# Attention and mLSTM parts of a decoder layer moved to other steps of the projection loop

### What is the reference?

```python
z = x @ w_in                      # q_a, k_a, v_a, indexer, q_m, k_m, v_m, o_m, gates
# sparse attention, 8 heads of 64: an indexer scores all causal keys, each query keeps the top 128
score = sum_h w_idx[h] * relu(q_idx[h] . k_idx * 32 ** -0.5)
idx = top_k(where(causal, score, NEG_BIG), 128)
s = q_a . k_a[idx] / 8 - slope[h] * (t - idx);  y_a = softmax(s) @ v_a[idx]
# mLSTM, 4 heads of 128: causal convolution of 4 taps and silu on q_m, k_m, then matrix memory
q_m, k_m = split(silu(conv4(concat(q_m, k_m))))
h = num / max(|den|, exp(-m))     # num, den: decayed, causal (q_m k_m^T) times v_m, summed
y_m = sigmoid(o_m) * groupnorm(h) * gn_w
x = LN(alpha * x + concat(y_a, y_m) @ w_out)
x = LN(alpha * x + hierarchical_moe(x))        # 4 groups of 8 experts, top 2 of one group
out = x + sigmoid(x @ w_ple_gate) * (p @ w_ple_proj)
```

### What was edited?

Six tables take the place of the fixed positions inside a group. They give the global step at which each part of each head or group is done: `ATTEND` the first of the six attention steps of a group, the others the parts of each mLSTM head. Attention starts at 12, 18, 24 and 30, before at 6, 14, 22 and 30. The mLSTM parts:

| part | before | after |
|---|---|---|
| decay row spread over partitions, and add (head 0's add is in the top-key rounds) | 3, 11, 19, 27 | 5, 13, 19, 27 |
| exponential of the decay | 4, 12, 20, 28 | 5, 13, 20, 28 |
| convolutions q, k (head 0's are in the top-key rounds) | 11+12, 19+20, 27+28 | 12+13, 19+20, 27+28 |
| tanh of the convolutions | 4+5, 12+13, 20+21, 28+29 | 6+7, 12+13, 19+20, 27+28 |
| q k products and weights, two steps from | 6, 14, 22, 30 | 10, 15, 22, 30 |
| numerator | 8, 16, 24, 32 | 12, 17, 24, 32 |
| copy of the hidden state | 9, 17, 25, 33 | 12, 17, 25, 33 |
| output part on VectorE | 10, 18, 26, end | 14, 18, 26, end |

Within a step the order changes too: VectorE now does add and convolutions, then the weights, then attention, then the output part. Before, attention of the group before came ahead of add and convolutions.

```diff
--- before.py
+++ after.py
@@ -314,6 +314,14 @@
 
         def wide(m):
             return m[:, RING * PW:6 * PW]
+
+
+
+        ATTEND = [12, 18, 24, 30]
+        BROADCAST, DECAY_EXP, DECAY_MASK = [5, 13, 19, 27], [5, 13, 20, 28], [5, 13, 20, 28]
+        CONV = [[None, 12, 19, 27], [None, 13, 20, 28]]
+        TANH = [[6, 12, 19, 27], [7, 13, 20, 28]]
+        HEAD_QK, HEAD_NUM, HEAD_HIDDEN, HEAD_OUT = [10, 15, 22, 30], [12, 17, 24, 32], [12, 17, 25, 33], [14, 18, 26, 34]
 
         GATE_E = 3
         RT_GROUP, RT_SECOND = 7, 24
@@ -551,10 +559,12 @@
                     split(i + RING)
                 if grp is not None and j == 1:
                     split_wide(grp)
-                if grp and j == 2:
-                    power(grp - 1)
-                if j == 4 and grp is not None:
-                    mask_decay(grp)
+                if grp is not None:
+                    for h in range(HM):
+                        if DECAY_MASK[h] == n - SMALL:
+                            mask_decay(h)
+                        if HEAD_OUT[h] == n - SMALL:
+                            power(h)
 
             def split_out(q):
                 pool.wait_ge(s_ohi, q + 1)
@@ -753,18 +763,18 @@
                     softmax(g, 2 * j + 1)
 
             def work(g, j):
-
-                if g < NG:
-                    if j == 4:
-                        lstm_exp(g)
-                    if j in (4, 5):
-                        conv_tanh(g, j - 4)
-                if g and j == 1:
-                    lstm_hidden(g - 1)
-                if g and j < 4:
-                    attention(g - 1, j + 2)
-                if g < NG and j >= 6:
-                    attention(g, j - 6)
+                now = STEPS * g + j
+                for h in range(HM):
+                    if DECAY_EXP[h] == now:
+                        lstm_exp(h)
+                    for c in range(2):
+                        if TANH[c][h] == now:
+                            conv_tanh(h, c)
+                    if HEAD_HIDDEN[h] == now:
+                        lstm_hidden(h)
+                for h in range(NG):
+                    if 0 <= now - ATTEND[h] < 6:
+                        attention(h, now - ATTEND[h])
 
             def round_x(c):
                 act.wait_ge(s_x[c], 16)
@@ -1142,21 +1152,22 @@
                     attn_out(g)
 
             def work(g, j):
-                if g and j < 4:
-                    attention(g - 1, j + 2)
-                if g < NG:
-                    if j == 3 and g:
-                        lstm_add(g)
-                        convolve(g, 0)
-                    if j == 4 and g:
-                        convolve(g, 1)
-                    if j >= 6:
-                        lstm_weight(g, 2 * j - 12)
-                        lstm_weight(g, 2 * j - 11)
-                    if j >= 6:
-                        attention(g, j - 6)
-                if 0 < g < NG and j == 2:
-                    lstm_out(g - 1)
+                now = STEPS * g + j
+                for h in range(HM):
+                    if h and BROADCAST[h] == now:
+                        lstm_add(h)
+                    for c in range(2):
+                        if CONV[c][h] == now:
+                            convolve(h, c)
+                    if 0 <= now - HEAD_QK[h] < 2:
+                        lstm_weight(h, 2 * (now - HEAD_QK[h]))
+                        lstm_weight(h, 2 * (now - HEAD_QK[h]) + 1)
+                for h in range(NG):
+                    if 0 <= now - ATTEND[h] < 6:
+                        attention(h, now - ATTEND[h])
+                for h in range(HM - 1):
+                    if HEAD_OUT[h] == now:
+                        lstm_out(h)
 
             gates()
             index_sum()
@@ -1638,18 +1649,18 @@
                         pv(g, 2 * j - 4 + e)
 
             def work(g, j):
-                if g and j == 0:
-                    lstm_num(g - 1)
-                if g and j < 4:
-                    attention(g - 1, j + 2)
-                if g < NG:
-                    if j == 3:
-                        lstm_broadcast(g)
-                    if j >= 6:
-                        lstm_qk(g, 2 * j - 12)
-                        lstm_qk(g, 2 * j - 11)
-                    if j >= 6:
-                        attention(g, j - 6)
+                now = STEPS * g + j
+                for h in range(HM):
+                    if HEAD_NUM[h] == now:
+                        lstm_num(h)
+                    if BROADCAST[h] == now:
+                        lstm_broadcast(h)
+                    if 0 <= now - HEAD_QK[h] < 2:
+                        lstm_qk(h, 2 * (now - HEAD_QK[h]))
+                        lstm_qk(h, 2 * (now - HEAD_QK[h]) + 1)
+                for h in range(NG):
+                    if 0 <= now - ATTEND[h] < 6:
+                        attention(h, now - ATTEND[h])
 
             for n in range(SMALL):
                 project(n)
```

### What does the profiler show before the change?

How to read it: one execution, slowest core, us unless ns; L and a number is a source line. 1 busy time by engine, 2 the same in 40 slices (tenths; PEclk the granted TensorE clock), 3 DMA queues, 4 the chain that set the end, 5 groups by cost and what they waited for, 6 DMA issues and landing times.

```text
span 769.8 us, 10052 instructions
## 1 busy us (share of the span) xinstructions
PE 657.2 (85%) x3798; PEld 465.2 (60%) x3798; DVE 341.8 (44%) x791; ACT 181.4 (24%) x346; POOL 217.9 (28%) x179
## 2 busy tenths in 40 slices
PE   4998749999999999799627999999999878861897
PEld 3767628787797787688514555555554344351776
DVE  3389994282283274626761112211121111139933
ACT  4265012422423313510210111111111111151230
POOL 6215301620530410641111333333333221133400
PEclk9959769999999999899867999999999999986899
DMA  6402300220120050066394688999999999655002
GB/s 250 150 1 83 138 0 0 76 117 1 56 109 1 1 219 0 2 242 286 125 405 135 239 316 341 418 417 412 415 415 416 415 417 417 270 203 240 1 27 83
DMA packets 30439, 151.21 MB, mean 196 GB/s; under 512 B 7309, under 2 KB 7565, under 8 KB 16433
## 3 DMA queue, kind: packets, MB, share of 16 engines
q1 hardware_dynamic: 23984, 142.08, 46.7%
q0 software_dynamic: 6400, 8.42, 3.1%
HBM read 148.36 MB, written 14.68 MB: 212 GB/s over the span
## 4 chain that ended last, share of the span: by engine, by line
PE 61%; DVE 18%; DMA 9%; SPq 5%; issue 3%; ACT 2%; POOL 1%; POOLq 0%; DVEq 0%; ACTq 0%
PE bank L1788 13%; PE bank L1497 9%; PE bank L1498 9%; PE bank L1499 9%; DMA slots<-in_w_exp_dram 7%; PE bank L1803 7%; SPq L404 4%; DVE raw L996 3%; PE bank L1577 3%; DVE small L992 3%; DVE res L1081 2%; PE bank L1778 2%; PE bank L1586 2%; PE bank L1598 2%; PE bank L1564 2%
## 5 line engine op out<-in xcount | busy, mean ns | idle before, releaser
L1497 PE MATMUL bank<-w_hi,a_hi 128*128 128x512 f32 (+1 forms) x272 | 105.4, 388 | 9.4 <-DVE w_lo L1463 6.3
L1498 PE MATMUL bank<-w_lo,a_hi 128*128 128x512 f32 (+1 forms) x272 | 103.3, 380 | 0.0
L1499 PE MATMUL bank<-w_hi,a_lo 128*128 128x512 f32 (+1 forms) x272 | 102.9, 378 | 0.0
L1426 DVE COPY rows_x<-bank 128x128 f32<-128x128 f32 x40 | 11.7, 292 | 203.7 <-PE bank L1795 105.8
L608 POOL DMA_INDIRECT pair_dram<-rows_x,row_put x40 | 40.5, 1013 | 173.9 <-ACT rows_x L854 173.9
L1788 PE MATMUL bank<-slots,rows_x 128*64 128x256 f32 x640 | 74.1, 381 | 9.3 <-DMA slots<-in_w_exp_dram 9.3
L1788 PE MATMUL bank<-raw,rows_x 128*64 128x256 f32 x640 | 75.2, 386 | 7.9 <-DMA raw<-in_w_exp_dram 6.3
L1497 PE MATMUL bank<-a_hi,w_hi 128*128 128x512 f32 (+1 forms) x176 | 70.9, 403 | 11.3 <-POOL w_lo L518 9.9
L518 POOL TENSOR_TENSOR w_lo<-raw,w_hi 128x1024 fp32r<-128x1024 f32 x19 | 45.2, 2386 | 122.8 <-ACT w_hi L662 122.7
L1788 PEld LDWEIGHTS bank<-slots,rows_x 128*64 128x64 f32 x640 | 46.1, 137 | 43.4 <-issue 18.9
L1788 PEld LDWEIGHTS bank<-raw,rows_x 128*64 128x64 f32 x640 | 46.6, 139 | 41.6 <-issue 17.2
(11 more groups left out here) (236 smaller groups left out, 959.0 us busy)
## 6 DMA issues: line engine op xcount, KB each, us to landing
raw<-in_w_exp_dram SPq DMA_DIRECT2D x48, 1024.0 KB
slots<-in_w_exp_dram SPq DMA_DIRECT2D x48, 1024.0 KB
raw<-in_w_in_dram SPq DMA_DIRECT2D x19, 512.0 KB, 3.8
raw<-in_w_wide_dram SPq DMA_DIRECT2D x4, 1536.0 KB, 6.7
raw<-in_w_out_dram SPq DMA_DIRECT2D x4, 1024.0 KB, 8.0
raw<-pair_dram SPq DMA_DIRECT2D x4, 1024.0 KB, 7.9
res<-in_xT_dram SPq DMA_DIRECT2D x4, 512.0 KB, 6.1
res<-in_x_dram SPq DMA_DIRECT2D x4, 512.0 KB, 5.3
```

The lines of the kernel that those rows point to most:

```text
L1497: t_.matmul(o, lh, rh, start=first, stop=False)
L1498: t_.matmul(o, lh, rl, start=False, stop=False)
L1499: return t_.matmul(o, ll, rh, start=False, stop=last)
```

### How fast was the old version?

| | before |
|---|---|
| median of 3 runs | 770.39 us (770.22 to 771.41) |
| the profiled execution | 771.58 us, span 769.8 us |
| busy share of the span | TensorE 85%, VectorE 44%, GpSimd 28%, ScalarE 24% |
| TensorE busy per 20 us, from 60 to 140 us | 14.75, 16.82, 10.25, 19.81 |
| TensorE busy per 20 us, from 140 to 300 us | 19.19, 19.47, 19.82, 19.19, 19.51, 19.81, 19.19, 20.00 |
| VectorE busy per 20 us, from 60 to 140 us | 19.86, 19.20, 18.99, 5.14 |

### What did the forecast say?

TensorE was taken to bound the kernel where the change acts, outside a hole between 98.5 and 120 us. New waits of +34 us less 16 us for the filled hole gave +18 us: 788 us, range 772 to 800.

### What happened to the run time?

Slower: a run takes 3.9% more time than it did.

| | before | after |
|---|---|---|
| median | 770.49 us | 801.44 us (798.35 to 802.12) |
| ratio, with its 95% interval | | 1.0392 [1.0363, 1.042] |
| the profiled execution, span | 771.58 us, 769.8 us | 798.35 us, 796.6 us |
| TensorE idle, from the first evacuation of the loop to that of step 30 | 22.2 us | 41.3 us |
| lost there to a clock below full, while TensorE was busy | 7.9 us | 16.5 us |

The change made the kernel slower by 31 us by the medians, and by 27 us in the two profiled executions (the one after was the fastest of its four). The last three rows are added up from windows of 4 us: length minus busy time, busy time times (1 - granted clock), busy time times granted clock.

The account below looks back on a forecast made before the run.

Parts of the forecast that it names:

- the direction: Whole kernel: the change makes it slower, chance 0.82; faster 0.15, same 0.03.
- The filled hole: TensorE's idle and half-clock stretch between 98.5 and 120 us: projections of steps 7 to 10 fill it, saving about 16 us.
- The later waits: TensorE behind the hole: waits for VectorE's copies and ScalarE's tanh, sum 35 us, about 1 us there before, so +34 us.
- step 20: TensorE's wait at step 20, for tanh behind a new evacuation, estimated at 3 us.
- Step 15: TensorE's wait at step 15, behind VectorE's output part, estimated at 4.5 us.
- the price of 9.4 us: VectorE's output part, read from 152.89 to 162.27 us before the change and counted as 9.4 us ahead of the copy.
- Step 27: TensorE's wait at step 27: VectorE needs 18 us before the copy ends, TensorE arrives after about 8; 9 us of waiting.
- step 19: TensorE's wait at step 19: VectorE needs 18 us before the copy ends, TensorE arrives after about 8; 10 us of waiting.
- The clock: TensorE behind long waits: the clock may halve for a while; no size given, left to the upper range.

### Why was the prediction wrong: the direction held, the size did not?

**The outcome.** The kernel went from 770.5 to 801.4 us, and with two causes removed the 31 us are gone. With VectorE's attention part put ahead of the mLSTM parts in a step, the changed kernel took 782.0 us, 19.5 us less. With the masks of the struck-out keys written to PSUM, so that VectorE did not wait for GpSimd, it took 790.7 us, 10.7 us less. With both it took 771.2 us (ratio 1.0004 [0.9983, 1.0025]). The main cause is the first: after the change every step has attention work, and TensorE's transposes (of the attention weights) wait for a short copy that stands on VectorE behind up to 17 us of mLSTM work. TensorE's waits for that copy were 3.0 us before and 25.3 us after, the longest 9.78 us.

**The filled hole: right, with some luck in the size.** The prediction said that holding the first group's attention back lets TensorE do later projections while VectorE searches the top keys, worth 16 us. Up to the evacuation of step 11 TensorE's idle time fell from 19.2 to 6.6 us and its lost clock (busy time times what the granted clock lacked of full) from 7.9 to 2.8 us, a gain of 17.7 us. Some 14 us of that are the hole: its 11.20 us wait and the half clock behind it went, and a wait of 2.68 us for ScalarE's evacuation came. The other 3.6 us lie ahead of it and were not forecast: a 6.99 us wait for the first head's decay row went, and one of 3.93 us for GpSimd came.

**The later waits: right in cause, mixed in size.** The prediction priced TensorE's waits behind the hole by what VectorE, or ScalarE's tanh, has to do first. Foreseen were 5.5, 4.5, 10, 3, 9 and 3 us at steps 13, 15, 19, 20, 27 and 28, together 35 us. Measured were 5.03, 0.87, 9.78, 2.38, 4.47 and 3.17 us, 25.7 us; that at step 20 was for ScalarE's softmax, the others for VectorE's copy. Step 15 was mis-sized because the output part took 6.6 us of VectorE's time there (166.01 to 172.56 us) and not 9.4: in the kernel before its first instruction took 1.02 us and its last 2.75, here 0.16 and 0.69. Both of the long ones ended within 0.6 us of a GpSimd subtraction beside them (151.50 to 153.88 and 159.35 to 161.80 us), and here GpSimd made none in that time: the price of 9.4 us held that neighbourhood without saying so. Step 27 was mis-sized for the same reason (6.4 us) and since TensorE came there later, with more of its own work ahead of the transpose. At step 19 the output part took 10.9 us, beside two subtractions, so 10 us was met in part by luck.

**The clock: the term left out of the sum, and the step that failed.** The prediction named half clock after long waits and kept it for the upper range. Behind the hole it cost 13.7 us, where the kernel before lost none. At the 9.78 us wait the granted clock was 0.50 from 212 to 224 us (TensorE worked again from 218.7 us), the lower of the two levels (1.2 of 2.4 GHz), and 0.97 in the next 4 us. After the 11.20 us wait of the kernel before it was 0.50 from 110 to 118 us. With it in the sum, 788 us would have been 802. That this is so near 801.4 is luck in part: 3.0 of the 13.7 us stand behind a wait that was not foreseen, the other misses nearly cancel, and the profiled execution, in which they are measured, was 27 us slower and not 31.

**The wait that was not foreseen.** The prediction took the top-key rounds to end when they did before. They ended 14 us later, at 132.1 instead of 118.0 us, and 10.6 us of that is one place: three VectorE instructions that had taken 0.90 us together took 11.52 us beside GpSimd's subtractions, and TensorE waited 7.05 us at step 11. (Of the rest, 2.5 us are a wait of VectorE for the first head's decay row, which TensorE now spreads two steps later.) The subtractions stood there because TensorE's early projections had freed their buffers early, so the gain of the hole brought this loss with it. With the half clock behind it (3.0 us) it is 10 us, and with the masks written to PSUM the kernel was 10.7 us faster. Its 7.05 us of idle time and the 9.3 us (35 - 25.7) by which the other waits were overrated nearly cancel, so the idle time behind the hole was 34.7 - 3.0 = 31.7 us where 34 was forecast. The Trainium skill, "SBUF — State Buffer", section "Who interferes with whom", says that VectorE's `tensor_scalar` in a two-port mode and GpSimd share a port pair under an exclusive lock, and that the second to issue fully blocks. The runs agree: the first of the three began 0.3 us after a GpSimd subtraction had begun and took 6.62 us, the last ended 0.3 us after GpSimd's last, and with a PSUM output the three took 1.48 us together beside the same GpSimd work.

**What became of the gain.** It did not survive any of the mendings. With both causes removed the kernel was level with the one before, and so it was with ScalarE's softmax put ahead of its mLSTM work too (ratio 1.0002 [0.9986, 1.0018]) and with the first group alone two steps later (0.999 [0.9971, 1.001]). In the kernel with both mended TensorE lost 17.7 us less up to step 11 and 16.6 us more from there to step 30 (19.6 against 3.0): waits of 2.27 us for a softmax that stands behind mLSTM work on ScalarE, one of 3.73 us for VectorE's copy behind the output part, and half clock behind them. It lost 4.1 us more behind the loop, in the profiled execution. There the mending itself costs: with attention first, VectorE makes the last head's weights behind the attention part of step 31, and all four kernels with that order lost 3.0 to 4.1 us there, where the two without it lost 0.1 us. What an order free of these waits, with the last step left as it was, would give was not tried.

### What carries over to other kernels?

A bottleneck engine that loses only 3 us in 134, as TensorE did before, depends on where the work of its helpers stands; before moving a part, list for each step what stands ahead, in every engine's own order, of the short instruction that the bottleneck waits for. Price each new wait with the half clock behind it: here 34.7 us of waits cost 13.7 us more. And a stage that starts earlier takes its helpers along, so look at what they will then run beside; a price read from one place holds that place's neighbours too, as the output part showed with 6.4 us alone and 10.9 us beside GpSimd.

### What did the hardware show?

- VectorE's fp32 `tensor_scalar` from SBUF to SBUF, three of them on 128x256 to 128x512, took 0.90 us together with GpSimd idle and 11.52 us beside GpSimd's `tensor_tensor`; with the output in PSUM, 1.48 us beside it. The `MAX8` groups of the top-key rounds (1.47 us for three) kept their length beside GpSimd.
- Three taps of a convolution, with both inputs in SBUF, took 2.33 us as a rule and 4.35 us in the run through PSUM, where they ran into a GpSimd subtraction.
- A VectorE `tensor_tensor` of only 128x4 took 0.17 us with GpSimd idle and 2.32 us beside a GpSimd `tensor_tensor` of 2.40 us, with which it ended.
- Behind a wait of TensorE of only 2.27 us stood 4 us at a granted clock of 0.63 and 4 us at 0.52, in the kernel with both mendings.
